# Key stage of an eight-core decoder layer: key transposes three steps behind, key copies split over two engines, other tiles turned on TensorE

## The chip, the cores and the metric

The kernel runs on the 8 cores of one Trainium2 chip. Each core is a set of engines that run their own instruction queues and meet at semaphores: TensorE (PE, matrix products and transposes into PSUM), VectorE (DVE), ScalarE (ACT), GpSimd (POOL), SyncE (SP, which here only issues transfers) and 16 DMA engines. The metric is the device time in microseconds of the slowest core from the first to the last instruction of one launch. Lower is better.

## What is computed

One decoder layer over 16384 positions of width 1024, with native sparse attention beside a pooling mixer, and then an MLP. The part that matters here makes keys and values for all positions:

```
h      = rms_norm(x) * (1 + scale) + shift
proj   = h @ w_in                      # columns: pool 512, q 512, then 6 x 128 and gates
kc, vc, k_sel, v_sel, k_win, v_win = the six groups of 128 columns (2 heads x 64)
k_cmp  = rms_norm(MLP over blocks of 32 positions of kc, stride 16)
v_cmp  = the same MLP form over vc
k_sel, k_win = rms_norm over each head's 64 numbers, times a gain
```

The attention stage later needs the keys with the 64 numbers of a head on the partitions and the positions along the row, so each tile of 128 positions of normalised keys must be transposed.

## The kernel before

The program has five stages with barriers between them: preparation (weights scaled by the modulation, lines up to 400), the key stage `stage_kv`, the own-queries stage, attention, and the MLP. Only the preparation's small bias row and the key stage are touched. Every core does the key stage for all 128 tiles of 128 positions.

The key stage is written by hand, as five instruction lists (`sp`, `pe`, `act`, `dve`, `pool`), each a loop over steps `s` = 0 to 133. In step s of its own list:

- DVE first copies a tile that TensorE turned out of PSUM (`dve_turn(s+1)`, L760), then normalises tile s+3 (`dve_x`, L747 and L753, f32 to the bf16 tile `xn`), scales the keys of tile s-1 (`dve_k`, L776 and L781, into `kn`), and sums the squares of tile s (`dve_ks`, L768). In every fourth step it adds the copies of the transposed keys (`dve_kt`) or the copy of the compression inputs (`dve_c`, L805, `cT`), which waits for the matmuls of the same step.
- ACT squares tile s+4 of x (L653, L655), takes the root for the keys of tile s-1 (L680), and squares the keys and copies the values of tile s (`act_k`, L662, L665, L672). The compression MLP's gelu comes between.
- PE projects tile s (`pe_p`, L544 and L545, into one of three PSUM banks), may turn tile s+2, transposes the keys of tile s-2 (`pe_kt`, L559 and L561), and in every fourth step does the compression projection of four tiles (`pe_c`, L581, 16 matmuls of 512 columns).
- SP issues the DMA transpose of tile s-4 (L504, from `xn` to `xT`) unless that tile is TensorE's, and then the load of tile s (L522). It waits for `xn` of tile s-3.
- POOL stores window keys and values of four tiles to memory (L935, L938) and prepares weights of the next stage in between (L885 to L893).

Tiles come in groups q of four. In each eight tiles, tiles 0, 4, 5, 6 and 7 also need window keys; they are projected with 512 columns, tiles 1, 2 and 3 with 256. The transposed selection keys go to PSUM bank 0. The transposed window keys go to bank 7 for even groups and to bank 1 for odd groups, and bank 1 is also where TensorE turns a tile of x (`pe_turn`, L572). So bank 1 must be emptied by `kwst` (L797) before the next turn, and the turned tile must be copied out before window keys come again. In text below, "position" is s modulo 8. An eight at whose positions 5 and 6 the compression's first matmuls stand (L609, 128 each) is called even, and the one after it, at whose positions 0, 1 and 2 the compression ends (L624, L816, L629, L726), odd. PSUM values read by DVE or ACT are copied with a gain per row: `KTx` L790 twice, once for each head's 64 partitions, then `kwst` L797.

Of the kernel before, what the change touches and what calls it, by code (L numbers as in the profile page):

```python
# [7 lines left out]
F32 = mybir.dt.float32  # L8
# [149 lines left out]
def build():  # L158
# [46 lines left out]
    with ExitStack() as es:  # L205
# [20 lines left out]
        with ExitStack() as att:  # L226
            m.KT = [m.big[:, g * 8192:(g + 1) * 8192].bitcast(BF16) for g in range(2)]
            m.Vsel = m.vreg[:].rearrange("p (a g d) -> p a g d", g=2, d=66)
            m.KC = [sb("KC%d" % g, [128, 1024], BF16, att) for g in range(2)]
            m.VO7 = sb("VO7", [128, 2, 324], BF16, att)  # L230
            m.VOn = sb("VOn", [128, 7, 2, 132], BF16, att)
            with ExitStack() as st:
                m.Wkv = sb("Wkv", [128, 8, 768], BF16, st)
                m.brow2 = sb("brow2", [33, 512], BF16, st)
# [54 lines left out]
def stage_prep(nc, m, st, sb, sem):  # L289
# [33 lines left out]
    def pool(e):  # L323
        e.memset(ones[:], 1.0).then_inc(g_set, 1)
        e.memset(m.onesb[:], 1.0)
        e.memset(m.epsc[:], EPS)
        e.memset(sh33[:], 0.0).then_inc(g_set, 1)
        e.memset(m.brow2[:], 0.0).then_inc(g_set, 1)
# [32 lines left out]
    def dve(e):  # L361
# [38 lines left out]
def stage_kv(nc, m, st, sb, sem):  # L400
# [10 lines left out]
    sq = sb("sq", [128, 2, 128], F32, st)  # L411
    kn = [sb("kn%d" % j, [128, 2, 128], F32, st) for j in range(2)]
    kwst = [sb("kwst%d" % j, [128, 128 + 384 * j], BF16, st) for j in range(2)]
# [25 lines left out]
    v_c, a_crt, p_ckt, a_kc, g_vc = sem("kv_v_c"), sem("kv_a_crt"), sem("kv_p_ckt"), sem("kv_a_kc"), sem("kv_g_vc")  # L439
    g_zero, g_one = sem("kv_g_zero"), sem("kv_g_one")  # L440
    d_wo = [sem("kv_d_wo%d" % r) for r in range(2)]
# [36 lines left out]
    def by_pe(s):  # L478

        return s % 8 in (4, 6)  # L480

# [34 lines left out]
    def sp(e):  # L516
        for s in range(NT + 6):
# [5 lines left out]
            if s == 4:  # L523
                e.dma_start(out=B2c[:], in_=m.b2_d[:, :].broadcast_to([128, 128])).then_inc(d_ov, 16)
                e.wait_ge(g_one, 2)
# [21 lines left out]
    def pe_kt(e, s):  # L547
        q, c0 = s // 4, (s % 4) * 128
        e.wait_ge(v_kn, s + 1)
        if s % 4 == 0 and q >= 1:  # L550
            e.wait_ge(v_kt, 3 * (q - 1) + 2)
        if s % 8 == 4:
            e.wait_ge(v_tt, n_pe(s + 3))
        if s % 8 == 0 and cmp_done(2, s + 1):
            e.wait_ge(v_c, CSTEPS * (cmp_done(2, s + 1) - 1) + 2)
        if s % 8 == 0 and cmp_done(4, s + 1):
            e.wait_ge(a_kc, cmp_done(4, s + 1))
        bs, bw = kt_banks(q)
        mm = e.transpose(out=bs[:, c0:c0 + 128], in_=kn[s % 2][:, 0, :], identity=ident[:])  # L559
        if window(s):  # L560
            mm = e.transpose(out=bw[:, c0:c0 + 128], in_=kn[s % 2][:, 1, :], identity=ident[:])  # L561
        mm.then_inc(p_kt, 1)

    def pe_turn(e, s):

        e.wait_ge(v_xn, s + 1)
        if s >= 8:
            e.wait_ge(v_kt, 3 * (2 * (s // 8) - 1) + 3)
        if n_pe(s) > 1:
# [26 lines left out]
    def pe_cmp(e, j, stage):  # L596
# [17 lines left out]
        if stage == 2:  # L614
            e.wait_ge(a_hid, 8 * j + 8)
            e.wait_ge(v_kt, 3 * (4 * j + 4 if j < 7 else 30) + 3)
            if j >= 1:
# [13 lines left out]
    def pe(e):  # L631
        for s in range(STEPS):
            if s < NT:
                pe_p(e, s)
            if s + 2 < NT and by_pe(s + 2):
                pe_turn(e, s + 2)
            if 0 <= s - 2 < NT:
                pe_kt(e, s - 2)
            c = cmp_at(s)
# [17 lines left out]
    def act_k(e, s):  # L657
# [5 lines left out]
        if s == 0:  # L663
            e.wait_ge(g_one, 4)
        ins = e.activation(out=m.Vsel[:, s, :, 0:64], in_=b[:, 128:256].rearrange("p (g d) -> p g d", g=2), func=AF.Copy)  # L665
        if window(s):
            if s % 4 == 0:
                if q < 2:
                    e.wait_ge(g_one, 6)
                else:  # L670
                    e.wait_ge(d_vw[q % 2], 16 * (q // 2))
            ins = e.activation(out=vwst[q % 2][:, s % 4, :, 0:64], in_=b[:, 384:512].rearrange("p (g d) -> p g d", g=2), func=AF.Copy)  # L672
        ins.then_inc(a_v, 1)

    def act_kr(e, s):
# [53 lines left out]
    def act(e):  # L729
        for s in range(4):  # L730
            act_x(e, s)
        for s in range(STEPS):
# [37 lines left out]
    def dve_k(e, s):  # L770
# [7 lines left out]
        e.wait_ge(a_v, s + 1)  # L778
        if s >= 2:
            e.wait_ge(p_kt, s - 1)  # L780
        e.tensor_tensor(out=kn[s % 2][:, 0:n, :].rearrange("p a (h d) -> p a h d", d=64),  # L781
                        in0=b[:, 0:256 * n].rearrange("p (a x) -> p a x", a=n)[:, :, 0:128].rearrange("p a (h d) -> p a h d", d=64),
# [3 lines left out]
    def dve_kt(e, q):  # L786
        e.wait_ge(p_kt, 4 * q + 4)
        for g in range(2):
            r = slice(g * 64, (g + 1) * 64)
            e.tensor_scalar(out=m.KT[g][r, q * 512:(q + 1) * 512], in0=kt_banks(q)[0][r, :], scalar1=cols[r, 40:41], scalar2=None,  # L790
                            op0=ALU.mult).then_inc(v_kt, 1)
# [42 lines left out]
    def dve(e):  # L834
        for s in range(3):
            dve_x(e, s)
        for s in range(STEPS):
# [72 lines left out]
    def pool(e):  # L910
        for h in range(2):
            e.dma_start(out=m.wst[h][:, 3072:3264].rearrange("p (k n) -> p k n", k=8),
                        in_=m.w_in.rearrange("(k p) n -> p k n", p=128)[64 * h:64 * h + 64, :, 1792:1816]).then_inc(d_wog, 16)
        e.memset(m.VO7[:], 0.0).then_inc(g_zero, 1)
        e.memset(m.VOn[:], 0.0).then_inc(g_zero, 1)
        e.memset(m.Vsel[:, NT, :, :], 0.0).then_inc(g_zero, 1)
        e.wait_ge(g_zero, 3)
        e.memset(m.VO7[:, :, 64:65], 1.0).then_inc(g_one, 1)
# [3 lines left out]
        for j in range(2):  # L922
            e.memset(vwst[j][:, :, :, 64:66], 1.0).then_inc(g_one, 1)
        for s in range(STEPS):
            if s >= 12 and s % 12 == 6 and s // 12 < 9:
# [5 lines left out]
            if s % 4 == 1 and 0 <= (s - 5) // 4 < NG:  # L931
                q = (s - 5) // 4
                n = n_win(q)
                e.wait_ge(v_kt, 3 * q + 3)
                e.dma_start(out=m.kw_scr[4 * q:4 * q + n, :, :].rearrange("s p t -> p s t"),  # L935
                            in_=kwst[q % 2][:, 0:n * 128].rearrange("p (s t) -> p s t", t=128)).then_inc(d_kw[q % 2], 16)
                e.wait_ge(a_v, 4 * q + 4)
                e.dma_start(out=m.vw_scr[4 * q:4 * q + n, :, :].rearrange("s p d -> p s d"),  # L938
                            in_=vwst[q % 2][:, 0:n, :, :].rearrange("p s g d -> p s (g d)")).then_inc(d_vw[q % 2], 16)
            c = cmp_at(s)  # L940
# [1373 lines left out]
```

## Time and profile before

| quantity | value |
|---|---|
| runs shown | 2832.44, 2886.71, 2928.24 us, median 2886.71 |
| profiled execution | 2840.3 us, its slowest core spans 2839.2 us |
| the eight cores of it | 2821.5 to 2839.2 us |
| key stage in the slowest core | from about 87 us (first projection) to about 700 us |
| TensorE busy in the whole span | 2460.7 us, 87% |
| VectorE, ScalarE, GpSimd busy | 1227.9, 1717.1, 531.1 us |

The profile is a trace of one execution. "Busy" counts instructions of an engine, idle time is the gap before an instruction, and the releaser is the instruction whose semaphore came last. The granted clock is TensorE's: 1.00 is 2.4 GHz, 0.50 is 1.2 GHz. The DMA share is the mean busy share of the core's 16 DMA engines; it can come out above 1.

### The profile page before, as it was taken

The numbers are of one execution on the slowest core, as the hardware profiler recorded it, in microseconds if no ns is written. First come the engines' busy times: TensorE is split into PE (matmuls) and PEld (weight loads), VectorE is DVE, ScalarE is ACT, GpSimd is POOL, SyncE is SP. The second block draws the span as 40 slices with busy tenths as digits, with TensorE's granted clock in tenths as the row PEclk, the third lists the DMA queues.
The fourth block names the chain that finished last, engine by engine and source line by source line (L and its number), as shares of the span: only waits on it lengthen the run. The fifth ranks groups of instructions, "written<-read, shape, count | busy, mean of one in ns | idle before, by whom it ended". The sixth has DMA issues, their size and how long they took to land. (4 is left out here: it accounts for less than half of the span.)

```text
span 2839.2 us, 47019 instructions; the slowest of 8 cores (2821.5 to 2839.2 us)
## 1 busy us (share of the span) xinstructions
PE 2460.7 (87%) x13736; PEld 1106.1 (39%) x13736; DVE 1227.9 (43%) x2706; ACT 1717.1 (60%) x2537; POOL 531.1 (19%) x436
## 2 busy tenths in 40 slices
PE   6687888887936999999999999998886688999999
PEld 1354444444512343444434434443332344333333
DVE  1455555554744131313123224333345445656665
ACT  0565555554426999999999999988875222111111
POOL 0112443341022000023332311330000110111110
PEclk8798888898968999999999999999998899999999
DMA  9898999893540101022121111110122341212202
GB/s 244 179 187 172 194 179 180 177 188 83 150 90 21 28 1 29 12 51 54 47 52 42 33 37 40 49 38 15 26 51 76 86 133 24 66 45 55 50 1 119
DMA packets 250489, 234.56 MB, mean 83 GB/s; under 512 B 174611, under 2 KB 207907, under 8 KB 249925
## 3 DMA queue, kind: packets, MB, share of 16 engines
q1 hardware_dynamic: 230726, 187.24, 28.6%
q0 software_dynamic: 19520, 44.31, 7.2%
q8 instruction: 124, 2.03, 0.3%
q14 instruction: 119, 0.97, 0.1%
HBM read 193.53 MB, written 25.45 MB: 77 GB/s over the span
## 5 line engine op out<-in xcount | busy, mean ns | idle before, releaser
L1818 ACT ACTIVATE PT<-bk 128x1024 bf16<-128x1024 f32 x1168 | 1137.7, 1024 | 163.0 <-PE bk L1675 99.7
L1675 PE MATMUL bk<-MQ,KTx 128*128 128x512 bf16 x2176 | 654.8, 381 | 26.7 <-DVE MQ L1962 17.3
L1694 PE MATMUL bk<-PT,Vreg 128*128 128x512 bf16 x2176 | 642.8, 379 | 11.5 <-DVE osb L1905 9.8
L2180 ACT ACTIVATE rst<-bk 128x512 f32<-128x512 f32 x128 | 76.3, 597 | 410.3 <-PE bk L2129 380.6
L1694 PEld LDWEIGHTS bk<-PT,Vreg 128*128 128x128 bf16 x2176 | 208.3, 97 | 283.1 <-issue 42.2
L1675 PEld LDWEIGHTS bk<-MQ,KTx 128*128 128x128 bf16 x2176 | 165.2, 98 | 254.5 <-issue 202.5
L2144 PE MATMUL bk<-W2b,hid 128*128 128x512 bf16 x1024 | 241.8, 378 | 21.2 <-DVE KTx L2250 17.6
L544 PE MATMUL bk<-Wkv,xT 128*128 128x512 bf16 (+1 forms) x1024 | 230.8, 376 | 32.3 <-DMA xT<-xn 32.1
L1921 DVE TENSOR_SCALAR rsc<-bk 128x1 f32<-128x1 f32 x128 | 20.0, 156 | 528.5 <-PE bk L1717 528.3
L2250 DVE TENSOR_TENSOR KTx<-bk,KTx 128x512 f32<-128x512 f32 x256 | 176.1, 691 | 80.8 <-PE bk L2144 62.8
L653 ACT ACTIVATE xjunk<-Woutb 128x1024 bf16<-128x1024 f32 x128 | 135.6, 1059 | 87.5 <-DMA Woutb<-xr 87.2
L2238 DVE TENSOR_TENSOR hid<-rst 128x512 bf16<-128x512 f32 x128 | 124.4, 988 | 110.7 <-ACT rst L2180 110.7
L544 PEld LDWEIGHTS bk<-Wkv,xT 128*128 128x128 bf16 x1024 | 108.8, 109 | 122.7 <-issue 53.0
L2144 PEld LDWEIGHTS bk<-W2b,hid 128*128 128x128 bf16 x1024 | 83.9, 96 | 177.8 <-issue 110.9
L581 PE MATMUL bk<-xT,Wkv 128*128 128x512 bf16 x512 | 125.2, 401 | 0.0
L2084 POOL TENSOR_TENSOR W2b<-Vreg,ga 128x1024 bf16<-128x1024 f32 x32 | 75.0, 2368 | 245.2 <-PE bk L2144 188.4
L2129 PE MATMUL bk<-hT,Vreg 128*128 128x512 bf16 x512 | 113.4, 380 | 5.5 <-DVE hT L2215 3.8
L753 DVE TENSOR_SCALAR xn<-Woutb,xst 128x1024 bf16<-128x1024 f32 x128 | 107.1, 837 | 24.5 <-DVE xst L747 22.1
L1845 POOL TENSOR_SCALAR wld<-wld,cols 128x512 f32<-128x512 f32 x56 | 87.3, 1558 | 158.3 <-DMA wld<-w_ada 158.3
L2129 PE MATMUL bk<-hT,W1b 128*128 128x512 bf16 x512 | 112.1, 379 | 1.7 <-ACT rst L2180 1.6
L1962 DVE CAST MQ<-bk 32x512 bf16<-32x512 f32 (+3 forms) x72 | 102.3, 1430 | 25.7 <-PE bk L1725 24.8
L1702 PE MATMUL bk<-MQ,KC 128*128 128x512 bf16 x172 | 61.8, 394 | 52.3 <-DMA t1t<-t 31.9
(237 smaller groups left out, 2977.9 us busy)
## 6 DMA issues: line engine op xcount, KB each, us to landing
Woutb<-xr SPq DMA_DIRECT2D x128, 512.0 KB, 5.7
wld<-w_ada POOLq DMA_DIRECT2D x64, 256.0 KB, 3.1
Vreg<-w_ff SPq DMA_DIRECT2D x32, 512.0 KB, 3.4
KTx<-xr SPq DMA_DIRECT2D x16, 512.0 KB, 5.0
out<-KTx SPq DMA_DIRECT2D x16, 512.0 KB, 2.7
KTx<-w_ada SPq DMA_DIRECT2D x2, 2048.0 KB, 18.6
xt_scr<-xT SPq DMA_DIRECT2D x16, 256.0 KB, 5.4
KTx<-w_in POOLq DMA_DIRECT2D x16, 256.0 KB, 8.2
```

Source lines behind the costliest of these rows:

```text
L544: e.matmul(o, lhsT=xT[q % 2][:, k, c0:c0 + 128], rhs=m.Wkv[:, k, 256:256 + n], start=(k == 0), stop=False)
L581: mm = e.matmul(banks[2 + h][:, :], lhsT=m.Wkv[:, k, h * 128:(h + 1) * 128], rhs=xT[q % 2][:, k, :], start=(k == 0), stop=(k == 7))
L653: e.activation(out=xjunk[:], in_=xs[s % NX], func=AF.Square, accum_out=xst[:, s % 4, 0:1]).then_inc(a_xs, 1)
L753: e.tensor_scalar(out=xn[s % 3][:], in0=xs[s % NX], scalar1=xst[:, s % 4, 2:3], scalar2=None, op0=ALU.mult).then_inc(v_xn, 1)
L1675: mm = e.matmul(o, lhsT=lk, rhs=MQ[p][g][:, s_ // 16, :], start=True, stop=(mk is None))
L1694: mm = e.matmul(OB[g], lhsT=lv, rhs=PT[n % NPT][:, g * 512:(g + 1) * 512], start=(idx == 0), stop=(idx == nb - 1))
L1818: e.activation(out=PT[n % NPT][:], in_=SC[n % 2][:], func=AF.Exp).then_inc(a_e, 1)
L1962: ins = e.tensor_copy(out=dst, in_=src.unsqueeze(2).broadcast_to([32, cnt, 4, 128]))
L2129: mm = e.matmul(banks[n % 2][:, :], lhsT=W1b[fg % 2][:, k, fc * 128:(fc + 1) * 128], rhs=hT[:, k, tb * 512:(tb + 1) * 512], start=(k == 0) ...
L2144: mm = e.matmul(banks[2 + n % 2][:, :], lhsT=hid[:, fc, i * 128:(i + 1) * 128], rhs=W2b[fg % 2][:, fc, hf * 512:(hf + 1) * 512], start=(fc ...
L2238: e.tensor_tensor(out=hid[:, fc, tb * 512:(tb + 1) * 512], in0=rst[n % 2][:], in1=rst[n % 2][:], op=ALU.mult).then_inc(v_h, 1)
L2250: e.tensor_tensor(out=x1[:, POS[i], hf * 512:(hf + 1) * 512], in0=banks[2 + n % 2][:, :], in1=x1[:, POS[i], hf * 512:(hf + 1) * 512], op=A ...
```

## The change

1. `pe_kt` runs three steps behind instead of two, with three `kn` buffers instead of two; `dve_kt` moves from position 1 and 5 to position 2 and 6 (steps with s % 4 == 2).
2. The second head's key copy goes to ScalarE (`act_kt`), in the same step as `dve_kt`, after `act_k`. VectorE keeps one of the two copies and `kwst`.
3. TensorE turns the tiles at position 5 and 7 instead of 4 and 6, so that the DMA transposes tiles 0, 1, 2, 3, 4 and 6.
4. GpSimd stores the values as soon as the four tiles' values stand, at s % 4 == 1, and the keys one step later, at s % 4 == 2; both now stand ahead of the weight work of their own step.
5. To pay for the third `kn` buffer, the bias row `brow2` moves into an unused corner of the key tensor. Two zeroing semaphores are merged.

```diff
-        return s % 8 in (4, 6)
+        return s % 8 in (5, 7)
...
         if s % 4 == 0 and q >= 1:
-            e.wait_ge(v_kt, 3 * (q - 1) + 2)
-        if s % 8 == 4:
+            e.wait_ge(v_kt, 2 * (q - 1) + 1)
+            e.wait_ge(a_kt, q)
+        if s % 8 == 4 and n_pe(s + 3):
             e.wait_ge(v_tt, n_pe(s + 3))
...
-            if 0 <= s - 2 < NT:
-                pe_kt(e, s - 2)
+            if 0 <= s - 3 < NT:
+                pe_kt(e, s - 3)
...
+    def act_kt(e, q):
+        e.wait_ge(p_kt, 4 * q + 4)
+        e.activation(out=m.KT[1][64:128, q * 512:(q + 1) * 512], in_=kt_banks(q)[0][64:128, :], func=AF.Copy,
+                     scale=cols[64:128, 40:41]).then_inc(a_kt, 1)
...
+            if s % 4 == 2 and 0 <= (s - 6) // 4 < NG:
+                act_kt(e, (s - 6) // 4)
...
-        if s >= 2:
-            e.wait_ge(p_kt, s - 1)
+        if s >= 3:
+            e.wait_ge(p_kt, s - 2)
...
-            if s % 4 == 1 and 0 <= (s - 5) // 4 < NG:
-                dve_kt(e, (s - 5) // 4)
+            if s % 4 == 2 and 0 <= (s - 6) // 4 < NG:
+                dve_kt(e, (s - 6) // 4)
```

TensorE's list at the start of an odd eight, from the compression projection on (L581 or L582). Before, L559 and L561 transpose keys, L572 turns x, L629 transposes the compressed keys:

```order
L581 MATMUL bk<-xT,Wkv 128x512 x16
L544 MATMUL bk<-Wkv,xT 128x256 x8
L545 MATMUL bk<-brow,onesb 128x256
L559 MATMUL bk<-ident_s,kn 128x128
L561 MATMUL bk<-ident_s,kn 128x128
L544 MATMUL bk<-Wkv,xT 128x256 x8
L545 MATMUL bk<-brow,onesb 128x256
L572 MATMUL bk<-identb,xn 128x128 x8
L559 MATMUL bk<-ident_s,kn 128x128
L561 MATMUL bk<-ident_s,kn 128x128
L629 MATMUL bk<-ident_s,ckn 128x128
L544 MATMUL bk<-Wkv,xT 128x256 x8
```

The same place in the changed kernel:

```order
L582 MATMUL bk<-xT,Wkv 128x512 x16
L544 MATMUL bk<-Wkv,xT 128x256 x8
L545 MATMUL bk<-KTx,onesb 128x256
L560 MATMUL bk<-ident_s,kn 128x128
L562 MATMUL bk<-ident_s,kn 128x128
L544 MATMUL bk<-Wkv,xT 128x256 x8
L545 MATMUL bk<-KTx,onesb 128x256
L560 MATMUL bk<-ident_s,kn 128x128
L562 MATMUL bk<-ident_s,kn 128x128
L630 MATMUL bk<-ident_s,ckn 128x128
L544 MATMUL bk<-Wkv,xT 128x256 x8
L573 MATMUL bk<-identb,xn 128x128 x8
```

The turn now stands one projection later, and the compressed keys' transpose stands ahead of it.

VectorE's list from the compression copy (L805) on, before:

```order
L805 TENSOR_SCALAR cT_0<-bk,bcol 128x16x32
L747 RECIPROCAL xst<-xst 128x1
L753 TENSOR_SCALAR xn<-Woutb,xst 128x1024
L776 RECIPROCAL kst<-kst 128x4
L781 TENSOR_TENSOR kn<-bk,kst 128x256
L768 TENSOR_REDUCE kst<-sq 128x2
L790 TENSOR_SCALAR KTx<-bk,cols 64x512 x2
L797 TENSOR_SCALAR kwst<-bk,cols 128x512
```

The same place in the changed kernel:

```order
L789 TENSOR_TENSOR kn<-bk,kst 128x256
L776 TENSOR_REDUCE kst<-sq 128x2
L755 RECIPROCAL xst<-xst 128x1
L761 TENSOR_SCALAR xn<-Woutb,xst 128x1024
L784 RECIPROCAL kst<-kst 128x2
L789 TENSOR_TENSOR kn<-bk,kst 128x128
L776 TENSOR_REDUCE kst<-sq 128x2
L796 TENSOR_SCALAR KTx<-bk,cols 64x512
L803 TENSOR_SCALAR kwst<-bk,cols 128x512
```

One whole step (L755 to L776) now stands between the first key scaling after the compression copy and the key copies, of which one is left.

## Rows read from the trace of the kernel before

**Rows 1.** Windows view, slowest core, key stage: busy us, clock, DMA share, GB/s.
```profile
100.00:684.00 584.00, 493.60 (x4088) 266.16 (x4086) 325.89 (x836) 327.15 (x956) 185.09 (x135) 0.89 0.89 176
```

**Rows 2.** Waits view, 100 to 684 us: engine, line, releaser, total us, times, longest.
```profile
DVE kst L776 <- ACT kst L680: 108.1, 42, 8.7
ACT xjunk L653 <- DMA Woutb<-xr: 77.2, 34, 5.3
...
PE bk L572 <- DVE kwst L797: 38.0, 15, 3.6
...
PE bk L559 <- DVE kn L781: 24.8, 10, 3.0
...
PE bk L544 <- DMA xT<-xn: 16.9, 12, 4.0
ACT vwst L672 <- DMA vw_scr<-vwst: 15.0, 11, 3.5
...
PE bk L559 <- DVE KTx L790: 9.6, 9, 2.8
```

**Rows 3.** Timeline of TensorE: start us, us, instruction, [idle before, releaser].
```profile
345.81 0.30 PE L559 MATMUL bk<-ident_s,kn 128*128 128x128 f32 x1 [3.04 <-DVE kn L781]
...
346.58 5.30 PE L581 MATMUL bk<-xT,Wkv 128*128 128x512 bf16 x16
351.72 1.04 PE L544 MATMUL bk<-Wkv,xT 128*128 128x256 bf16 x8
...
357.64 1.01 PE L572 MATMUL bk<-identb,xn 128*128 128x128 bf16 x8 [3.21 <-DVE kwst L797]
```

**Rows 4.** Timeline of TensorE, the even eight after it.
```profile
377.95 3.62 PE L581 MATMUL bk<-xT,Wkv 128*128 128x512 bf16 x16
381.40 1.04 PE L544 MATMUL bk<-Wkv,xT 128*128 128x256 bf16 x8
...
386.84 0.61 PE L572 MATMUL bk<-identb,xn 128*128 128x128 bf16 x8 [2.61 <-DVE kwst L797]
...
391.34 3.57 PE L544 MATMUL bk<-Wkv,xT 128*128 128x512 bf16 x8
```

**Rows 5.** Timeline of VectorE, around the odd eight's start.
```profile
349.25 0.29 DVE L832 TENSOR_REDUCE cst<-ckn 128x2 f32<-128x128 f32 x1
351.99 0.75 DVE L805 TENSOR_SCALAR cT<-bk,bcol 128x512 bf16<-128x512 f32 x1 [2.46 <-PE bk L581]
```

**Rows 6.** Timeline of VectorE, the even eight.
```profile
382.34 0.15 DVE L747 RECIPROCAL xst<-xst 128x1 f32<-128x1 f32 x1
...
384.28 1.52 DVE L790 TENSOR_SCALAR KTx<-bk,cols 64x512 bf16<-64x512 f32 x2
385.84 0.75 DVE L797 TENSOR_SCALAR kwst<-bk,cols 128x512 bf16<-128x512 f32 x1
...
389.47 0.17 DVE L776 RECIPROCAL kst<-kst 128x2 f32<-128x2 f32 x1 [1.88 <-ACT kst L680]
389.87 0.29 DVE L781 TENSOR_TENSOR kn<-bk,kst 128x128 f32<-128x128 f32 x1 [0.24 <-DVE kst L776]
390.08 0.28 DVE L768 TENSOR_REDUCE kst<-sq 128x2 f32<-128x128 f32 x1
```

**Rows 7.** Timelines of ScalarE and of SP's queue, the even eight.
```profile
387.57 1.06 ACT L653 ACTIVATE xjunk<-Woutb 128x1024 bf16<-128x1024 f32 x1 [4.13 <-DMA Woutb<-xr]
...
377.28 3.82 SPq L504 DMA_TRANSPOSE xT<-xn  x1
381.20 0.51 SPq L522 DMA_DIRECT2D Woutb<-xr  x1
```

**Rows 8.** Instruction groups by line, key stage: count, busy us, mean ns, idle before.
```profile
L790 DVE TENSOR_SCALAR KTx<-bk,cols 64x512 bf16<-64x512 f32 x62 | 46.2, 745 | 1.0
...
L701 ACT ACTIVATE cT<-bk,bcol 128x512 bf16<-128x512 f32 x32 | 22.4, 701 | 30.5 <-PE bk L581 30.5
```

**Rows 9.** Timeline, all engines: a normalisation beside GpSimd's weight work.
```profile
359.62 3.38 POOL L885 TENSOR_SCALAR KTx<-KTx,cols 64x1024 bf16<-64x1024 f32 x1
...
360.12 1.99 DVE L753 TENSOR_SCALAR xn<-Woutb,xst 128x1024 bf16<-128x1024 f32 x1 [0.18 <-DVE xst L747]
```

More of the change, by code:

```diff
@@ L233, in build @@
                 m.Wkv = sb("Wkv", [128, 8, 768], BF16, st)
-                m.brow2 = sb("brow2", [33, 512], BF16, st)
+                m.brow2 = m.KT[1][0:33, 15360:15872]
                 m.bcol = sb("bcol", [128, 2], F32, st)
@@ L327, in pool @@
         e.memset(sh33[:], 0.0).then_inc(g_set, 1)
-        e.memset(m.brow2[:], 0.0).then_inc(g_set, 1)
+        e.memset(m.brow2, 0.0).then_inc(g_set, 1)
         e.wait_ge(d_wst[3], 16)
@@ L387, in dve @@
         e.wait_ge(g_set, 3)
-        e.tensor_copy(out=m.brow2[:], in_=brow[:, 256:768]).then_inc(v_b, 1)
+        e.tensor_copy(out=m.brow2, in_=brow[:, 256:768]).then_inc(v_b, 1)
         e.wait_ge(v_b, 3)
@@ L411, in stage_kv @@
     sq = sb("sq", [128, 2, 128], F32, st)
-    kn = [sb("kn%d" % j, [128, 2, 128], F32, st) for j in range(2)]
+    kn = [sb("kn%d" % j, [128, 2, 128], F32, st) for j in range(3)]
     kwst = [sb("kwst%d" % j, [128, 128 + 384 * j], BF16, st) for j in range(2)]
@@ L439, in stage_kv @@
     v_c, a_crt, p_ckt, a_kc, g_vc = sem("kv_v_c"), sem("kv_a_crt"), sem("kv_p_ckt"), sem("kv_a_kc"), sem("kv_g_vc")
-    g_zero, g_one = sem("kv_g_zero"), sem("kv_g_one")
+    g_one, a_kt = sem("kv_g_one"), sem("kv_a_kt")
     d_wo = [sem("kv_d_wo%d" % r) for r in range(2)]
@@ L524, in sp @@
                 e.dma_start(out=B2c[:], in_=m.b2_d[:, :].broadcast_to([128, 128])).then_inc(d_ov, 16)
-                e.wait_ge(g_one, 2)
+                e.wait_ge(g_one, 5)
                 for g in range(2):
@@ L550, in pe_kt @@
         if s % 4 == 0 and q >= 1:
-            e.wait_ge(v_kt, 3 * (q - 1) + 2)
-        if s % 8 == 4:
+            e.wait_ge(v_kt, 2 * (q - 1) + 1)
+            e.wait_ge(a_kt, q)
+        if s % 8 == 4 and n_pe(s + 3):
             e.wait_ge(v_tt, n_pe(s + 3))
[L554 to L557, printed above, removed]
+        if s % 8 == 0 and cmp_done(2, s + 2):
+            e.wait_ge(v_c, CSTEPS * (cmp_done(2, s + 2) - 1) + 2)
+        if s % 8 == 0 and cmp_done(4, s + 2):
+            e.wait_ge(a_kc, cmp_done(4, s + 2))
         bs, bw = kt_banks(q)
-        mm = e.transpose(out=bs[:, c0:c0 + 128], in_=kn[s % 2][:, 0, :], identity=ident[:])
+        mm = e.transpose(out=bs[:, c0:c0 + 128], in_=kn[s % 3][:, 0, :], identity=ident[:])
         if window(s):
-            mm = e.transpose(out=bw[:, c0:c0 + 128], in_=kn[s % 2][:, 1, :], identity=ident[:])
+            mm = e.transpose(out=bw[:, c0:c0 + 128], in_=kn[s % 3][:, 1, :], identity=ident[:])
         mm.then_inc(p_kt, 1)
@@ L567, in pe_turn @@
         if s >= 8:
-            e.wait_ge(v_kt, 3 * (2 * (s // 8) - 1) + 3)
+            e.wait_ge(v_kt, 2 * (2 * (s // 8) - 1) + 2)
         if n_pe(s) > 1:
@@ L615, in pe_cmp @@
             e.wait_ge(a_hid, 8 * j + 8)
-            e.wait_ge(v_kt, 3 * (4 * j + 4 if j < 7 else 30) + 3)
+            e.wait_ge(v_kt, 2 * (4 * j + 4 if j < 7 else 30) + 2)
             if j >= 1:
@@ L663, in act_k @@
         if s == 0:
-            e.wait_ge(g_one, 4)
+            e.wait_ge(g_one, 7)
         ins = e.activation(out=m.Vsel[:, s, :, 0:64], in_=b[:, 128:256].rearrange("p (g d) -> p g d", g=2), func=AF.Copy)
@@ L668, in act_k @@
                 if q < 2:
-                    e.wait_ge(g_one, 6)
+                    e.wait_ge(g_one, 9)
                 else:
@@ L778, in dve_k @@
         e.wait_ge(a_v, s + 1)
-        if s >= 2:
-            e.wait_ge(p_kt, s - 1)
-        e.tensor_tensor(out=kn[s % 2][:, 0:n, :].rearrange("p a (h d) -> p a h d", d=64),
+        if s >= 3:
+            e.wait_ge(p_kt, s - 2)
+        e.tensor_tensor(out=kn[s % 3][:, 0:n, :].rearrange("p a (h d) -> p a h d", d=64),
                         in0=b[:, 0:256 * n].rearrange("p (a x) -> p a x", a=n)[:, :, 0:128].rearrange("p a (h d) -> p a h d", d=64),
@@ L787, in dve_kt @@
         e.wait_ge(p_kt, 4 * q + 4)
[L788 to L791, printed above, removed]
+        e.tensor_scalar(out=m.KT[0][0:64, q * 512:(q + 1) * 512], in0=kt_banks(q)[0][0:64, :], scalar1=cols[0:64, 40:41], scalar2=None,
+                        op0=ALU.mult).then_inc(v_kt, 1)
         if q >= 2:
@@ L794, in dve_kt @@
         n = 128 * n_win(q)
-        if q % 2 == 0 and cmp_done(4, 4 * q + 5):
-            e.wait_ge(a_kc, cmp_done(4, 4 * q + 5))
+        if q % 2 == 0 and cmp_done(4, 4 * q + 6):
+            e.wait_ge(a_kc, cmp_done(4, 4 * q + 6))
         e.tensor_scalar(out=kwst[q % 2][:, 0:n], in0=kt_banks(q)[1][:, 0:n], scalar1=cols[:, 41:42], scalar2=None, op0=ALU.mult).then_inc(v_kt, 1)
@@ L913, in pool @@
                         in_=m.w_in.rearrange("(k p) n -> p k n", p=128)[64 * h:64 * h + 64, :, 1792:1816]).then_inc(d_wog, 16)
[L914 to L917, printed above, removed]
+        e.memset(m.VO7[:], 0.0).then_inc(g_one, 1)
+        e.memset(m.VOn[:], 0.0).then_inc(g_one, 1)
+        e.memset(m.Vsel[:, NT, :, :], 0.0).then_inc(g_one, 1)
+        e.wait_ge(g_one, 3)
         e.memset(m.VO7[:, :, 64:65], 1.0).then_inc(g_one, 1)
@@ L924, in pool @@
         for s in range(STEPS):
+            if s % 4 == 1 and 0 <= (s - 5) // 4 < NG:
+                q = (s - 5) // 4
+                n = n_win(q)
+                e.wait_ge(a_v, 4 * q + 4)
+                e.dma_start(out=m.vw_scr[4 * q:4 * q + n, :, :].rearrange("s p d -> p s d"),
+                            in_=vwst[q % 2][:, 0:n, :, :].rearrange("p s g d -> p s (g d)")).then_inc(d_vw[q % 2], 16)
+            if s % 4 == 2 and 0 <= (s - 6) // 4 < NG:
+                q = (s - 6) // 4
+                n = n_win(q)
+                e.wait_ge(v_kt, 2 * q + 2)
+                e.dma_start(out=m.kw_scr[4 * q:4 * q + n, :, :].rearrange("s p t -> p s t"),
+                            in_=kwst[q % 2][:, 0:n * 128].rearrange("p (s t) -> p s t", t=128)).then_inc(d_kw[q % 2], 16)
             if s >= 12 and s % 12 == 6 and s // 12 < 9:
@@ L930, in pool @@
                 pool_wog(e, s)
[L931 to L939, printed above, removed]
             c = cmp_at(s)
```

## The prediction, made before the changed kernel ran

> **What bounds the kernel now.** I read the windows of the key stage first. From 100 to 684 us TensorE is busy 493.6 us of 584, at a granted clock of 0.89, and the DMA engines have a share of 0.89 [rows 1]. TensorE has 90 us of idle time there, VectorE and ScalarE have about 260 each. So the stage's end is set by TensorE, by its gaps and by the lower clock behind them, with the transfers not far below.
>
> Then the waits. TensorE waits 38.0 us in 15 turns for the window-key copy `kwst`, 24.8 us in 10 key transposes for `kn`, 16.9 us for DMA-transposed tiles and 9.6 us for the key copy `KTx` [rows 2]. The sum is 89.3 us, all of its idle time. ScalarE waits 77.2 us for loads of x, and VectorE 108.1 us for ScalarE's root [rows 2]; these two are one delay, since ScalarE's list has the square of a new tile ahead of the root.
>
> Last the timelines. A wait costs more than itself: behind the 3.04 us wait for `kn` the 16 matmuls of the compression projection take 5.30 us, where the same 16 take 3.62 us at full clock [rows 3, 4]. 8 matmuls of 512 columns take 3.57 us behind the turn's wait [rows 4], about double.
>
> **The change part by part.** A and B take waits away, C moves one, D and E have cover.
>
> A, the wait for `kn`. With the transposes three steps behind, keys of tile 5 are wanted at the odd eight's start, not those of tile 6, which the gelu on ScalarE had delayed. The wait of 3.04 us goes; it stands seven times at this length, 21.3 of the row's 24.8 us. With the clock (5.30 - 3.62) TensorE would win 4.72 us each time. But VectorE comes next. It ends its own work at 349.25 + 0.29 = 349.54 and had waited until 351.99 for the projection to end [rows 5]. From there its chain up to `kwst` is gapless, and the turn hangs on it. So 2.45 us are taken each time, 7 x 2.45 = 17 us. Bounds: nothing (another engine late by as much), and 7 x 4.72 = 33.
>
> B, the wait for `KTx`. It has 9.6 us. TensorE now asks for the copy one projection later, and VectorE does it first in a step and once instead of twice. I take all of it, 9 us. The end below is nothing.
>
> C, the wait for `kwst`. I count from the first projection after the compression projection, 381.40 [rows 4]. Before: `kwst` ends at 385.84 + 0.75 = 386.59, so 5.2 us later. After: one more VectorE step ahead of it, 384.28 - 382.34 = 1.94, and one `KTx` of 0.76 fewer [rows 6], so 6.4 us. TensorE has one projection and key transpose more to do until then, about 1.5 us; thus the wait keeps its size, 2.6 us then and about 2.4 now. In odd eights I take 0. In even eights a new link comes in. The added step holds the key scaling of tile 1, which needs ScalarE's root, which stands behind the square of tile 6, whose load is late: 4.13 us waited, started at 387.57 [rows 7], and VectorE goes on at 389.47 [rows 6]. From there to the end of `kwst` it takes 390.08 - 389.47 + 0.20 + 2 x 0.76 = 2.3 us, so 391.8, the turn and a pair of key transposes follow in some 1.2 us, and the 512-column projection of tile 4 starts near 393.2, where it now starts at 391.34 [rows 4]. That is 1.9 us lost in this eight. Its load was late by 4.13 us; the mean late load is 77.2 / 34 = 2.3 us [rows 2], and in that proportion I take 1.0 us for each even eight. 8 x 1.0 = 8 us lost; bounds: the waits get 0.2 us shorter in all 16 eights, 3 won, and 8 x 1.9 = 15 lost.
>
> D, the copy on ScalarE. The trace has no ScalarE copy of 64 x 512. The nearest is the 128x512 one of L701, 701 ns [rows 8], so 32 x 0.70 = 22 us more on ScalarE, for 32 x 0.745 = 24 us less on VectorE. ScalarE is idle for 257 of 584 us [rows 1], and the copy stands where it has done the root and the square of its step. What is queued behind it is the square of the next tile of x, which itself mostly waits for a load. Cost 0; if that cover is gone, 22 us.
>
> E, the stores. Values go out two projections earlier. ScalarE's 15.0 us of waits for the value buffer [rows 2] go, in its own idle time: gain 0, at most 15. The key store leaves one step later with a buffer that is asked for two groups later: 0. SP's list has the same number of transfers. Five DMA transposes now stand in a row, tiles 0 to 4, and the load of tile 8 behind the fifth. `brow2`, the third `kn` buffer and the merged semaphore cost nothing on any engine: same instructions.
>
> A further effect: GpSimd's weight work follows the key store and so moves a step later, towards the chain of C. The row shows what that does: a normalisation beside it took 1.99 us [rows 9], where the group's usual time is 0.75. If it hits the chain in half of the 16 eights, it is 8 x 1.24 = 10 us. I take 0 and keep 10 for the range. The Trainium skill, page "SBUF — State Buffer", section "SBUF: two separate sides", calls the port pair of VectorE and GpSimd an exclusive lock in which the loser is fully blocked. By it a normalisation that arrives at the start of an instruction of 3.38 us would wait all of that, 8 x 3.4 = 27 us by an estimate; the row above shows a smaller price.
>
> The sum: -17 (A) -9 (B) +8 (C) = -18. The profiled execution took 2840.3 us, so 2822. That execution is 46 us below the median of the runs shown, and near the fastest of them (2832.4); the runs spread over 96 us. I predict against the profiled one.
>
> **The rivals.**
> - Loads take it all. The DMA share is 0.89 over the stage [rows 1]. When TensorE runs without gaps, the loads that are late now are later by what was won, and the stage keeps its pace. For: 77.2 us of late loads [rows 2], and an SP queue in which one DMA transpose takes 3.82 us to issue, with the load behind it at 381.20 [rows 7]. Against: the odd eights, where A lies, have no late load. Time 2835 to 2855.
> - Every gap closes. If VectorE, with 24 us less, keeps ahead, the 89 us of idle go and part of the clock with them (0.89 to 0.95 of 494 us is 30). More than 57 us are then won: about 2760. For: VectorE's large idle share. Against: its chain in C is gapless, and TensorE has only about 4 us of work in its 6.4.
> - Slower: a fifth DMA transpose in a row ahead of the load of tile 8. If it takes 3.8 us to issue as in [rows 7], ScalarE is late by that at position 4, VectorE too, and TensorE waits in each eight. 16 x 3.8 = 61 us, less the 18: 2883. With the clock behind each wait (1.7 us) 2910. It decides for slower by 2% from 4.8 us per eight on. Against: the load of tile 9 now follows at once, and in the trace the loads of tiles 8 and 9 have slack of several us, since TensorE's long steps come there.
> - The split does nothing, since turn and `kwst` keep their distance and A is eaten by VectorE: 2840.
>
> **How the numbers follow.** Forecast, 2805 to 2835: 0.60. Loads take it, or nothing is won, 2835 to 2855: 0.22. Every gap closes, below 2783: 0.12. Slower mechanism: 0.06. About 2% is what a measurement of this kernel can tell from no change. The forecast and the second case lie within it: 0.82 the same, 0.12 faster, 0.06 slower. The range: downwards A at 33, B at 9, C's 3 and a part of E's 15 won give -50, so 2790. Upwards the loads' case gives 2855, and since repeated runs of one kernel here lie up to 46 us over the profiled one, I put the end at 2882. The likeliest case's own range, against the profiled execution, is 2795 to 2845.
>
> **What would show it.** Right: TensorE's wait for `kn` near 0 (from 24.8), its wait for `KTx` below 2 us, the odd eight's compression projection at 3.6 us instead of 5.3, the turn's wait still 30 to 40 us, now released by `kwst` at position 3, ScalarE's copy near 0.7 us, and no wait for the value buffer. In even eights the step before `kwst` shows VectorE waiting for ScalarE's root. Wrong: the turn's wait well below 25 us (then VectorE is not the next bound, and it is faster than I say), or new waits of TensorE for DMA-transposed tiles or of ScalarE for loads above 110 us (then the transfers are).

## The result, and the profile after

The changed kernel takes 2821.64 us, the median of six runs from 2819.88 to 2825.36. The kernel before took 2835.59 us, the median of six runs from 2832.44 to 2928.24. The ratio of the two is 0.9954, with a 95% interval of 0.9941 to 0.9966, so 13 us faster with an interval of 10 to 17, and within 2%. The median of 2886.71 us shown ahead of the prediction came from three runs, two of them slower by a state that any kernel's run can fall into, and the ratio leaves such runs out. On another chip the changed kernel gave 0.9936 (0.9910 to 0.9961).

The slowest core of the profiled execution spans 2819.3 us, against 2839.2 before; the mean of its eight cores is 2811.8 us, against 2828.4. The last compression's first matmuls start at 684.48 us before and at 662.70 us now. The windows view of the slowest core up to about there, with the columns of [rows 1]:

```profile
100.00:664.00 564.00, 487.35 (x4125) 264.50 (x4125) 302.86 (x799) 346.69 (x981) 181.88 (x136) 0.89 0.89 182
```

The stretch is 20 us shorter than that of [rows 1], though it ends 1.3 us behind those matmuls and that one 0.5 us ahead of them. TensorE's idle time in it went from 584 - 493.60 = 90.4 us to 564 - 487.35 = 76.7 us, its busy time from 493.6 to 487.4 us. So about 14 us are idle time and 6 us busy time. VectorE has 23 us less work, ScalarE 20 us more. The busy time is mostly the clock's. The compression projection's row, from the view of instruction groups by line (columns as in [rows 8]), before and now:

```profile
L581 PE MATMUL bk<-xT,Wkv 128*128 128x512 bf16 x512 | 125.2, 401 | 0.0
```

```profile
L582 PE MATMUL bk<-xT,Wkv 128*128 128x512 bf16 x512 | 115.8, 379 | 0.0
```

The same 512 matmuls take 9.4 us less, since fewer of them ran at 1.2 GHz; other matmuls give back 3 us.

The starts of the compression projections, which stand at position 0 and 4 of every eight, show where the time went. From step 16 to step 128 they bound seven even and seven odd eights. The sums in us, each the mean over the eight cores of the profiled execution:

| from one compression projection to the next | before | changed | difference |
|---|---|---|---|
| position 0 to 4 of the even eights | 121.3 | 132.2 | +10.9 |
| position 4 of the even to 0 of the odd eights | 176.4 | 152.4 | -24.0 |
| position 0 to 4 of the odd eights | 122.4 | 124.2 | +1.8 |
| position 4 of the odd to 0 of the even eights | 97.8 | 92.7 | -5.1 |
| together | 518.0 | 501.5 | -16.5 |

So the change wins in the second half of each eight and loses in the first half of the even ones.

The waits view of the same stretch, to be laid beside [rows 2]:

```profile
DVE kst L784 <- ACT kst L686: 108.3, 48, 8.3
ACT xjunk L654 <- DMA Woutb<-xr: 86.9, 40, 8.1
...
PE bk L544 <- DMA xT<-xn: 40.1, 14, 6.6
...
PE bk L630 <- DVE ckn L822: 19.1, 7, 3.0
...
PE bk L573 <- DVE kwst L803: 10.6, 11, 1.7
...
PE bk L544 <- DVE kn L789: 1.7, 3, 1.3
```

The wait for `kn` fell from 24.8 us to 1.7, the wait for `KTx` from 9.6 us to nothing, the wait for `kwst` at the turn from 38.0 us to 10.6. That is 60 us of waits gone. Two grew: 16.9 us for DMA-transposed tiles became 40.1, and 19.1 us for the compressed keys `ckn` are new.

The start of an odd eight, TensorE's timeline (columns as in [rows 3]):

```profile
336.44 3.62 PE L582 MATMUL bk<-xT,Wkv 128*128 128x512 bf16 x16
339.89 1.04 PE L544 MATMUL bk<-Wkv,xT 128*128 128x256 bf16 x8
...
346.09 0.45 PE L630 MATMUL bk<-ident_s,ckn 128*128 128x128 f32 x1 [2.77 <-DVE ckn L822]
346.49 1.86 PE L544 MATMUL bk<-Wkv,xT 128*128 128x256 bf16 x8
...
349.31 1.01 PE L573 MATMUL bk<-identb,xn 128*128 128x128 bf16 x8 [0.63 <-DVE kwst L803]
```

No wait stands ahead of the projection any more, and its 16 matmuls take 3.62 us instead of the 5.30 of [rows 3]. VectorE in the same place:

```profile
342.59 0.29 DVE L838 TENSOR_REDUCE cst<-ckn 128x2 f32<-128x128 f32 x1
342.79 0.74 DVE L811 TENSOR_SCALAR cT<-bk,bcol 128x512 bf16<-128x512 f32 x1
...
345.65 0.29 DVE L822 TENSOR_TENSOR ckn<-ctok,cst 128x128 f32<-128x128 f32 x1
...
347.67 0.73 DVE L796 TENSOR_SCALAR KTx<-bk,cols 64x512 bf16<-64x512 f32 x1
348.32 0.73 DVE L803 TENSOR_SCALAR kwst<-bk,cols 128x512 bf16<-128x512 f32 x1
```

Where VectorE had waited 2.46 us for the projection [rows 5], it now starts `cT` the moment its own work ends, 2.7 us after TensorE finished the projection at 336.44 + 3.62 = 340.06. VectorE is behind, and TensorE meets it twice: at the compressed keys' transpose and at the turn.

The start of an even eight looks otherwise. TensorE, SP's queue, and the windows view of that time:

```profile
445.35 1.04 PE L544 MATMUL bk<-Wkv,xT 128*128 128x256 bf16 x8
...
453.10 1.86 PE L544 MATMUL bk<-Wkv,xT 128*128 128x256 bf16 x8 [6.13 <-DMA xT<-xn]
...
458.74 1.65 PE L544 MATMUL bk<-Wkv,xT 128*128 128x256 bf16 x7 [2.83 <-DMA xT<-xn]
```

```profile
440.25 3.40 SPq L504 DMA_TRANSPOSE xT<-xn  x1
443.75 0.51 SPq L522 DMA_DIRECT2D Woutb<-xr  x1
...
445.16 8.46 SPq L504 DMA_TRANSPOSE xT<-xn  x1
453.72 0.51 SPq L522 DMA_DIRECT2D Woutb<-xr  x1
```

```profile
438.00:442.00 4.00, 4.00 (x20) 1.74 (x19) 2.94 (x10) 3.86 (x10) 2.06 (x4) 1.00 1.07 241
442.00:446.00 4.00, 4.00 (x23) 2.06 (x21) 2.41 (x5) 3.19 (x11) 3.83 (x2) 1.00 1.31 170
446.00:450.00 4.00, 0.97 (x7) 0.39 (x4) 2.52 (x7) 0.64 (x4) 3.85 (x2) 1.00 1.22 87
```

TensorE waits 6.13 us, and 2.83 us again, for tiles that the DMA transposes. One such transpose takes 8.46 us to issue, while the DMA share is 1.31 and 1.22. The kernel before has such long issues too:

```profile
336.38 8.11 SPq L504 DMA_TRANSPOSE xT<-xn  x1
```

By these rows the changed kernel has one limit in each kind of eight: VectorE's chain in the odd ones, the transfers in the even ones.

### The profile page after: what moved, and what is told of

The parts are those of the page before. It is cut to its first block and busy times, and to the rows that moved or that the text cites. A ratio compares the mean times of both kernels' runs of the same rounds, so it can differ in the third digit from the quotient of the medians.

```text
span 2819.3 us, 47082 instructions; the slowest of 8 cores (2803.4 to 2819.3 us)
## 1 busy us (share of the span) xinstructions
PE 2459.2 (87%) x13736; PEld 1106.3 (39%) x13736; DVE 1205.4 (43%) x2674; ACT 1739.9 (62%) x2569; POOL 526.8 (19%) x436
## 5 line engine op out<-in xcount | busy, mean ns | idle before, releaser
L582 PE MATMUL bk<-xT,Wkv 128*128 128x512 bf16 x512 | 115.8, 379 | 0.0
```

The lines of the kernel that those rows point to most:

```text
L582: mm = e.matmul(banks[2 + h][:, :], lhsT=m.Wkv[:, k, h * 128:(h + 1) * 128], rhs=xT[q % 2][:, k, :], start=(k == 0), stop=(k == 7))
```

## The experiments

All ratios below are against the kernel before on the same chip, with their 95% intervals. 0.001 is 2.8 us. The four kernels that undo a part of the change ran on one chip; the third turned tile, the two with half loads and the later transpose of compressed keys ran on a second; the changed kernel again, the turned tiles alone and the two with loads first ran on a third. Where a kernel is set beside the changed one, the two numbers are its distances from 0.9954 and from 0.9936; each is uncertain by 5 us or more.

**The changed kernel again.** No edit.

> The changed kernel itself, on the chip of the three kernels beside it, to have them compared on one chip. All theories: 0.9954 of before within 0.003, so 8 to 20 us faster than before.

Measured: 0.9936 (0.9910 to 0.9961). The two results overlap. Differences below 0.003 between kernels of different chips are not told apart here.

**Both key copies on VectorE.**

```diff
-            if s % 4 == 2 and 0 <= (s - 6) // 4 < NG:
-                act_kt(e, (s - 6) // 4)
...
-        e.tensor_scalar(out=m.KT[0][0:64, ...], in0=kt_banks(q)[0][0:64, :], ...).then_inc(v_kt, 1)
+        for g in range(2):
+            r = slice(g * 64, (g + 1) * 64)
+            ins = e.tensor_scalar(out=m.KT[g][r, ...], in0=kt_banks(q)[0][r, :], ...)
+        ins.then_inc(v_kt, 1)
```

> The changed kernel with both key copies on VectorE again (the rest of the change stays). Theory A (the gain is from the lag of three steps and from where the turn stands; VectorE's chain to kwst sets the turn): kwst comes 0.76 us later in each eight, so TensorE's wait for it grows from 10.6 to about 20 us, and the kernel is 5 to 12 us slower than the changed one, that is 1 to 8 us faster than before. Theory B (VectorE's 24 us are the whole gain): as slow as before, 13 us or more over the changed one. Theory C (transfers set the pace): within 3 us of the changed kernel.

Measured: 0.9982 (0.9963 to 1.0001), so 5 us faster than before, by an interval that just reaches no gain, and 8 to 13 us slower than the changed kernel. Its waits, 100 to 663 us:

```profile
PE bk L572 <- DVE kwst L803: 20.8, 13, 2.7
...
PE bk L559 <- DVE KTx L795: 6.3, 8, 1.3
```

The wait for `kwst` doubled from 10.6 us, as theory A said, and part of the wait for `KTx` returned. So the split pays through VectorE's chain. Its size, 8 to 13 us, is rough: the interval touches that of the changed kernel on one side and theory B's no gain on the other.

**Key transposes two steps behind again.**

```diff
-            if 0 <= s - 3 < NT:
-                pe_kt(e, s - 3)
+            if 0 <= s - 2 < NT:
+                pe_kt(e, s - 2)
...
-            if s % 4 == 2 and 0 <= (s - 6) // 4 < NG:
-                dve_kt(e, (s - 6) // 4)
+            if s % 4 == 1 and 0 <= (s - 5) // 4 < NG:
+                dve_kt(e, (s - 5) // 4)
```

ScalarE's copy moves with it.

> The changed kernel with the key transposes two steps behind again and the key copies at positions 1 and 5 (turned tiles 5 and 7, the split and the stores stay). Theory A: the 3.04 us waits for kn come back seven times with the slow projection behind them, and the wait for KTx in part, while the wait for kwst is nearly gone, as turn and copy are then two steps apart: 10 to 20 us slower than the changed kernel, so within 5 us of before. Theory B: the lag is worth nothing, as fast as the changed kernel. Theory C: within 5 us of the changed kernel.

Measured: 0.9982 (0.9947 to 1.0016), so 5 us faster than before and 8 to 13 us slower than the changed kernel. Its waits:

```profile
PE bk L544 <- DMA xT<-xn: 49.1, 19, 6.1
PE bk L560 <- DVE kn L789: 21.7, 7, 3.3
PE bk L560 <- DVE KTx L796: 15.9, 9, 2.1
```

The seven waits for `kn` are back and the turn does not wait at all. The interval reaches from the changed kernel to no gain, so the size stays rough; the place is as theory A said.

**TensorE turns tiles 4 and 6 again, with the lag of three.** The turn has to stand behind the key transposes of its step then.

```diff
-        return s % 8 in (5, 7)
+        return s % 8 in (4, 6)
...
-            if s + 2 < NT and by_pe(s + 2):
-                pe_turn(e, s + 2)
             if 0 <= s - 3 < NT:
                 pe_kt(e, s - 3)
+            if s + 2 < NT and by_pe(s + 2):
+                pe_turn(e, s + 2)
```

> The changed kernel with TensorE turning tiles 4 and 6 again; the turn then has to stand behind the key transposes of its step, since it needs their copy. Theory A: turn and kwst come in the same step, the wait for kwst rises from 10.6 to 35 to 55 us, 10 to 30 us slower than the changed kernel. Theory B: VectorE's time is unchanged, so the same as the changed kernel. Theory C: tile 5 instead of tile 4 by DMA, a little better for the loads, same or faster than the changed kernel.

Measured: 0.9987 (0.9975 to 0.9999), 9 to 14 us slower than the changed kernel. Its waits:

```profile
PE bk L573 <- DVE kwst L803: 72.4, 15, 6.3
PE bk L544 <- DMA xT<-xn: 23.5, 10, 6.4
```

The wait for `kwst` is more than theory A gave it, 72.4 us, nearly twice that of the kernel before. With the lag, the split and the stores but without the moved turn this wait gets worse than it was; moving the turn is what lets the lag pay.

**The stores together again**, keys first, at position 2 and 6, behind the weight work of their step.

```diff
-            if s % 4 == 1 and 0 <= (s - 5) // 4 < NG:
-                ...
-                e.dma_start(out=m.vw_scr[...], ...)          # ahead of the weight work
+            if s % 4 == 2 and 0 <= (s - 6) // 4 < NG:
+                e.dma_start(out=m.kw_scr[...], ...)          # behind the weight work
+                e.wait_ge(a_v, 4 * q + 4)
+                e.dma_start(out=m.vw_scr[...], ...)
```

> The changed kernel with both stores behind each other again and behind the weight work of their step, keys first, both at position 2 and 6. Theory A: ScalarE's waits for the value buffer come back (15 us or more) in its idle time, the total changes by 0 to 4 us. Theory D (the earlier value stores are what paid): 10 us or more slower than the changed kernel.

Measured: 0.9981 (0.9969 to 0.9993), 8 to 13 us slower than the changed kernel. Its waits:

```profile
ACT vwst L673 <- DMA vw_scr<-vwst: 89.2, 21, 8.2
...
PE bk L610 <- ACT cT L707: 11.4, 4, 4.0
...
PE bk L544 <- DVE xT L768: 6.5, 5, 2.7
```

Theory A expected 0 to 4 us and is wrong here. ScalarE waits 89.2 us for the value buffer, where the kernel before waited 15.0 with its stores one step earlier, and TensorE waits for ScalarE's `cT`. Beside the changed kernel the value store is later in three ways here: by a step, behind the key copy, and behind the weight work. Which of them does it is not shown; that with the lag of three the old way of storing would cost most of the gain is.

**A third tile of eight turned on TensorE.**

```diff
-        return s % 8 in (5, 7)
+        return s % 8 in (5, 6, 7)
```

> The changed kernel with TensorE turning a third tile of eight (5, 6 and 7), so one DMA transpose less per eight, for 0.45 us more on TensorE and 0.6 us more on VectorE. Theory A (even eights are held up by late transposed tiles and late loads): those waits, 40.1 and 86.9 us, fall by a third or more, the kernel is 3 to 15 us faster than the changed one. Rival (the engines' own work is the bound): 16 x 0.45 = 7 us slower or more.

Measured: 0.9956 (0.9941 to 0.9971), the same as the changed kernel. The wait for transposed tiles is 43.9 us in 17, against 40.1 in 14; loads are waited for 71.0 us. Neither side of the expectation came. The tile taken off the DMA is not one of those that TensorE waits for, which stand nearly all at positions 2 and 3, and the 7 us that the rival counted for it did not show.

**Half loads, in the changed kernel and in the kernel before.**

```diff
-                e.dma_start(out=xs[s % NX], in_=m.xr[s * 128:(s + 1) * 128, :]).then_inc(d_x[s % NX], 16)
+                e.dma_start(out=xs[s % NX][:, 0:512], in_=m.xr[s * 128:(s + 1) * 128, 0:512]).then_inc(d_x[s % NX], 16)
```

> The changed kernel with only the left half of each row of x loaded in the key stage from tile 4 on (the other half is what lies in the buffer, so the results are not the layer's). It takes away 32 MB of transfers and no instruction. Theory A: the waits for transposed tiles and loads go almost wholly, about 40 us with the clock behind them another 10 to 15: 25 to 55 us faster than the changed kernel. Rival (transfers hidden): 0 to 5 us.

> The kernel before with the same half loads. Its waits for transposed tiles are only 16.9 us. Theory A (the change gains 30 us or more on the engines and gives half back to the transfers): 10 to 25 us faster than before, so that the two kernels with half loads lie 25 to 45 us apart instead of 13 to 20. Rival (the change gains the same whatever the transfers do): 13 to 20 us apart.

Both kernels leave out the right half of each row of x from tile 4 on, so what they compute is not the layer.

Measured: 0.9860 (0.9840 to 0.9879) for the changed kernel, 0.9933 (0.9913 to 0.9952) for the one before. Half of the loads' bytes costs the changed kernel 0.9954 - 0.9860, so 27 us, and the old one 19 us. The waits of the two, changed kernel first:

```profile
ACT xjunk L654 <- DMA Woutb<-xr: 26.3, 14, 5.5
PE bk L630 <- DVE ckn L822: 23.0, 8, 3.8
PE bk L544 <- DMA xT<-xn: 19.1, 10, 5.7
PE bk L573 <- DVE kwst L803: 16.7, 12, 2.4
```

```profile
PE bk L572 <- DVE kwst L797: 43.0, 15, 3.6
ACT xjunk L653 <- DMA Woutb<-xr: 29.5, 19, 3.1
PE bk L559 <- DVE kn L781: 21.3, 7, 3.0
```

Transfers do hold up the key stage in both kernels, and with fewer bytes the changed kernel's wait for transposed tiles halves. Its stretch from position 0 to 4 of the even eights takes 117.8 us instead of 132.2, which is 14.4 of the 17.9 us that the sum of the four stretches falls. With half loads the two lie 0.0073 apart, 21 us, against 13 or 18 us with whole loads. The intervals of this difference are some 8 us wide to either side, so how much of the gain the transfers take back can't be said from it; the 25 to 45 us of theory A were not reached.

**The compressed keys' transpose one step later.**

```diff
-            at = (s0, s0 + 1, s0 + 2, s0 + 3, s0 + 4) if j == 7 else (s0, s0 + 1, s0 + 3, s0 + 4, s0 + 5)
+            at = (s0, s0 + 1, s0 + 2, s0 + 3, s0 + 4) if j == 7 else (s0, s0 + 1, s0 + 3, s0 + 4, s0 + 6)
```

> The changed kernel with the transpose of the compressed keys (and its copy on ScalarE) one step later, at position 3 behind the turn. Its wait of 2.66 to 2.96 us in each of seven odd eights (19.1 us) goes. Theory A (VectorE's chain to kwst is right behind it): the wait moves for the larger part to kwst, 0.7 us to some 3 us, and 0 to 6 us are won. Rival (it is the whole cost): 15 to 25 us faster than the changed kernel.

Measured: 0.9944 (0.9926 to 0.9962). Its waits:

```profile
PE bk L544 <- DMA xT<-xn: 47.7, 20, 6.1
PE bk L573 <- DVE kwst L803: 16.6, 8, 2.6
PE bk L544 <- DVE kn L789: 12.9, 8, 2.3
```

The 19.1 us are gone, but the wait for `kwst` grew by 6.0 us and that for `kn` by 11.2, which are later links of the same VectorE work, and that for transposed tiles by 7.6. That is theory A in that the wait moves and little or nothing is won, though it gave `kwst` the larger part.

**The turned tiles alone, in the kernel before.**

```diff
-        return s % 8 in (4, 6)
+        return s % 8 in (5, 7)
```

> The kernel before with one part of the change alone: TensorE turns tiles 5 and 7 instead of 4 and 6, the lag, the copies and the stores stay as they were. The turn of tile 5 then stands two steps behind the copy into kwst. Theory A: the 38 us of waits for kwst are gone, the waits for kn (24.8) and KTx (9.6) stay, and of what is won the transfers take back the larger part through waits for transposed tiles (16.9 rises to 40 or more): 0 to 12 us faster than before. Rival (each part is needed for any gain): within 2 us of before or slower.

Measured: 0.9993 (0.9973 to 1.0013), no gain. Its waits:

```profile
PE bk L559 <- DVE KTx L790: 27.8, 13, 2.9
PE bk L544 <- DMA xT<-xn: 22.2, 16, 4.3
PE bk L559 <- DVE kn L781: 21.3, 7, 3.0
PE bk L559 <- DVE xT L760: 12.1, 8, 2.7
```

All 38 us of waits for `kwst` are gone, yet not to the transfers, as theory A had it, but to VectorE again: 27.8 us for `KTx` (from 9.6) and 12.1 us for the copy of the turned tile, since the key transposes now meet the copies right behind. The wait for transposed tiles rose only from 16.9 to 22.2 us. The ratio, 2 us with 6 to either side, does not choose between theory A and the rival.

**Loads ahead of the transposes on SP's queue.**

```diff
-            if 0 <= s - NX < NT and not by_pe(s - NX):
-                sp_turn(e, s - NX)
             if NX <= s < NT:
                 e.wait_ge(v_xn, s - NX + 1)
                 e.dma_start(out=xs[s % NX], ...).then_inc(d_x[s % NX], 16)
+            if 0 <= s - NX < NT and not by_pe(s - NX):
+                sp_turn(e, s - NX)
```

> The changed kernel with each load of x issued ahead of the DMA transpose of its step on SP's queue instead of behind it. Theory A1 (loads are late because they stand behind transposes that take up to 3.8 us to issue): ScalarE's 86.9 us of waits for loads fall to 50 or less, and the kernel is 3 to 15 us faster than the changed one. Rival A2 (the transfer engines as a whole are full, so the order on the queue only swaps one wait for another): the waits for transposed tiles grow by what the loads win, within 3 us of the changed kernel.

Measured: 0.9943 (0.9921 to 0.9966), beside 0.9936 for the changed kernel on the same chip. Its waits:

```profile
PE bk L544 <- DMA xT<-xn: 46.3, 28, 4.7
PE bk L630 <- DVE ckn L822: 18.6, 7, 2.8
ACT xjunk L654 <- DMA Woutb<-xr: 9.3, 9, 2.6
PE bk L573 <- DVE kwst L803: 7.2, 5, 2.0
```

Two of these waits in the changed kernel on that chip:

```profile
ACT xjunk L654 <- DMA Woutb<-xr: 79.4, 40, 6.7
...
PE bk L544 <- DMA xT<-xn: 39.0, 16, 6.4
```

ScalarE's waits for loads fell from 79.4 us to 9.3, so their lateness was due to the order on the queue. TensorE's waits for transposed tiles rose from 39.0 us in 16 times to 46.3 in 28, and nothing was won. The four stretches, as means of the eight cores, show a trade, as rival A2 said: from position 0 to 4 of the even eights 123.8 us against 132.5 in the changed kernel on that chip, from position 4 of the even to 0 of the odd ones 150.9 against 152.0, but from position 0 to 4 of the odd ones 126.3 against 124.6, and from there to the even ones 98.6 against 92.6. So the late loads do cost time in the even eights, some 9 us, and putting them first costs nearly as much elsewhere, through the transposes behind them.

**Loads first and the compressed keys later, together.** Both edits above.

> Loads ahead of the transposes together with the compressed keys' transpose one step later. Theory A1: 3 to 20 us faster than the changed kernel, the two waits being in different eights. Rival A2: within 3 us of the changed kernel.

Measured: 0.9933 (0.9907 to 0.9959). Theory A1 does not come. TensorE waits 60.3 us for transposed tiles and 7.7 us for `kwst`. The number is the lowest of the full kernels, but by less than the intervals; no version that beats the changed kernel was found.

## Why the prediction was right, and where a step failed

The predicted time was 2822 us and the measured one 2821.64, and that they meet so closely is luck. The working took 18 us off one profiled execution of 2840.3 us, which lies 4.7 us above the median of 2835.59; the ratio gives 13 us (10 to 17), and the profiled executions 16.6 us in the mean of the cores. The two errors cancel. By its terms:

- **A, the wait for `kn` (-17): right in its mechanism and near in its size.** It fell to 1.7 us, the projection runs at 3.62 us, and VectorE comes next as counted: `cT` starts where its own work ends, in all seven odd eights. From there to the end of `kwst` it takes 349.05 - 342.79 = 6.3 us, where 6.4 had been counted from the projection's end. With the lag undone the seven waits come back. The stretches on both sides of the odd eights' start changed by -24.0 + 1.8 = -22 us. The 4.72 us were not the same in each eight, as the working had it: in the kernel before, two of the seven projections ran at 3.62 us already and two took 6.1. VectorE's seven waits for it, 0.83 to 3.83 us, add up to 17.1, so that 7 x 2.45 held for the sum.
- **B, the wait for `KTx` (-9): right** in that it is gone; the stretch in which it stood, from position 4 of the odd to 0 of the even eights, became 5.1 us shorter. The runs add that this needs both the lag and the split: 15.9 us with the lag undone, 6.3 us with the split undone.
- **C, the wait for `kwst` (+8): the failed step.** It said that the wait keeps its size, and that in even eights the late load reaches `kwst` through ScalarE's root. The wait fell from 38.0 to 10.6 us, and with the new waits for transposed tiles both signs that the prediction had named for being wrong are there. In odd eights the time is still lost, but 2.77 us of it at the compressed keys' transpose, which the order rows show ahead of the turn and which the working left out; with the 0.63 us at the turn it is 3.4 us, near the 3.21 us of [rows 3]. In even eights VectorE does wait for the root ahead of `kwst` (1.91 us at 376.82), but TensorE is stopped ahead of the turn by another link: at position 2 or 3 it waits for a DMA-transposed tile, 40.1 us where there were 16.9. The first half of the even eights became 10.9 us longer, near the 8 reckoned, but by this other path. The run with the loads first took some 9 us out of it, so the late loads have a part in these waits; how much is theirs and how much the transposes' own stays open. The three waits that stand in place of the one are 19.1 + 10.6 + 40.1 = 69.8 us, against 38.0 + 16.9 = 54.9 before, so 15 us lost. The working had 8 here and had counted only 17 of A's 21.3 us of waits. So the sum came out near: A and B removed 32.7 us of waits, 15 came back in these places and some 4 in small ones, and the clock gave 6, together 20 against the 18 predicted.
- **D, the copy on ScalarE (0): right.** 31 copies in the stretch took 682 ns each, 0.70 was taken from the nearest row. Undoing the split made the kernel some 8 to 13 us slower, a gain that the sum had inside B and C and not by itself.
- **E, the stores (0): right for the sum, wrong in its reason.** It called the value buffer's waits covered. They are, at 15.0 us, and in the changed kernel they are gone; but with the lag of three and the stores together a step later they are 89.2 us and cost 8 to 13 us. That the moved bias row costs nothing was argued, and no run undoes it.

The clock's mean stayed at 0.89: the projection of each odd eight is at full clock now, while matmuls behind the new waits of even eights are at half, as the 1.86 us for 8 matmuls of 256 columns at 453.10 shows, where the granted clock is 0.50 from 453 to 455 us; they take 1.04 at 445.35.

Some of the working's figures are off without changing what it decides: 391.8 + 1.2 is 393.0 and not 393.2; the slower case reaches 2% at 4.7 us per eight and not 4.8; 89 us off 2840.3 is 2751 and not 2760, with no help of the clock; and 46 us over the profiled execution lies the median of the three runs, the highest 88.

Of the rivals, the one that the loads take all had the right place, the transfers in even eights, but took a part only. Not every gap closed, as 76.7 us of idle time are left, and the split did not do nothing. The slower one, five DMA transposes in a row, did not come, though one transpose took 8.46 us to issue, more than the 3.8 us reckoned. The kernel before, with its shorter rows of transposes, has an issue of 8.11 us, so the row of five is not shown to make them long. With tiles 4 and 6 turned again TensorE waited 23.5 us for transposed tiles instead of 40.1, but behind a wait for `kwst` of 72.4 us, so that run does not settle what the fifth transpose costs. GpSimd's weight work beside a normalisation still lengthens it: eleven took from 1.29 to 2.60 us on the slowest core, where the kernel before had eight from 1.28 to 2.49 and 0.75 is usual. Together that is some 3 us more, of the 10 kept for the range.

## What to carry over

When an engine's waits are moved by a lag, follow each instruction that the lag passes, and not only the one that waited: here the change without the moved turn, without the lag, without the split or with the old stores wins 4 to 5 us of 13, and the moved turn by itself 2 us that can't be told from nothing, since each hands the wait to another link. And the length of another engine's wait is not its cost: 70 of the 79 us of late loads were taken away, some 9 us came out of one stretch, nearly as much went into others, and the end did not move. Sums by stretch show such a trade where the total shows nothing.

## What the runs showed of the hardware

One DMA transpose from SP took from 1.22 us to 8.46 us to issue in the changed kernel. Of the fifteen that took 3 us or more between 100 and 600 us, twelve fell into time with a DMA share above 1; the short ones stood at shares from 0.03 to 1.43. So long issues go with full transfer engines, but full engines do not make every issue long. What stands behind a long one on SP's queue starts late: the load behind the 8.46 us is issued at 453.72. Leaving half the bytes of each load away shortened the median landing of a transpose from 4.8 to 3.9 us and of a load from 5.6 to 3.9 us, though the number of packets was about the same (150621 and 149935).
